# When the weights of an expert's place are asked for, in the expert loop of a two-layer decoder trunk

## What was changed

The three matrices of a place are asked for in one call, which waits for the down product of place e - 4, and the order on the queue becomes gate, up, down of place e, then gate, up, down of place e + 1. Nothing else differs.

```diff
@@ -549,14 +549,7 @@
                 chosen = {}
                 for e in range(FIXED, E):
                     chosen[e] = sp.value_load(ids[0:1, e - FIXED:e - FIXED + 1], min_val=0, max_val=E - 1)
-                    if e < NSLOT:
-                        load_expert(l, e, e % 4, chosen[e])
-                        continue
-
-                    load_expert(l, e, e % 4, chosen[e], parts="gu")
-                    if e > NSLOT:
-                        load_expert(l, e - 1, (e - 1) % 4, chosen[e - 1], parts="d")
-                load_expert(l, E - 1, (E - 1) % 4, chosen[E - 1], parts="d")
+                    load_expert(l, e, e % 4, chosen[e])
                 overflow_sync(sp, l)
```

## The computation

```python
def grouped_moe(h, w_router, b_router, w_gate, w_up, w_down):
    t = h.reshape(b * s, d)                       # 512 x 1024
    ...                                           # top-2 experts of one group for each token
    for e in range(N_EXPERTS):                    # 16
        hid = jax.nn.silu(t @ w_gate[e]) * (t @ w_up[e])          # 1024 x 256 each
        out = out + gates[:, e:e + 1] * (hid @ w_down[e])         # 256 x 1024
```

## Where the time went without the edit

| what | value |
|---|---|
| median of 3 runs | 661.55 us (661.39 to 662.57) |
| profiled execution's own time | 660.03 us |
| its span | 658.3 us |
| TensorE (PE) busy | 618.1 us (94%) |
| VectorE (DVE) busy | 352.5 us (54%) |
| chain that ended last | PE 81%, DVE 11%, DMA 4% |
| DMA moved | 203.37 MB, mean 309 GB/s |
| weight transfers | 512.0 KB each; landing 8.6 to 16.1 us (medians) after issue |

### Its profile

One profiled execution on the slowest core, in us unless ns is written; L12 is line 12 of the kernel. 1 busy time (PEld: TensorE's weight loads), 2 busy tenths in 40 slices (PEclk: granted clock), 3 DMA queues, 4 the chain that ended last, 5 costly groups with the idle time before them and its releaser, 6 DMA issues.

```text
span 658.3 us, 8101 instructions
## 1 busy us (share of the span) xinstructions
PE 618.1 (94%) x2775; PEld 316.4 (48%) x2775; DVE 352.5 (54%) x704; ACT 164.9 (25%) x413; POOL 89.5 (14%) x77
## 2 busy tenths in 40 slices
PE   4999999999999996899999999999699999999994
PEld 3455544444444443455544454368345554445442
DVE  3206497979997656865423132264796432313216
ACT  5100322323333322212112121142421211212113
POOL 0020000100000104122313211000122121321100
PEclk9999999999999998999999999999899999999998
DMA  8999986798788887799999999583779999999954
GB/s 317 363 363 352 384 300 235 237 382 299 261 308 298 327 292 234 251 407 374 342 350 358 336 338 311 186 320 151 256 247 405 378 354 339 371 346 332 320 166 166
DMA packets 68327, 203.37 MB, mean 309 GB/s; under 512 B 9449, under 2 KB 18781, under 8 KB 68284
## 3 DMA queue, kind: packets, MB, share of 16 engines
q1 hardware_dynamic: 58980, 183.63, 75.2%
q0 software_dynamic: 8656, 18.49, 11.3%
q10 hardware_dynamic: 648, 0.71, 0.3%
HBM read 189.90 MB, written 22.59 MB: 323 GB/s over the span
## 4 chain that ended last, share of the span: by engine, by line
PE 81%; DVE 11%; DMA 4%; issue 2%; ACT 1%; ACTq 0%; DVEq 0%; POOLq 0%
PE ps L1945 18%; PE psY L1763 12%; PE psY L1981 10%; PE ps L1934 7%; PE psY L1823 4%; PE psY L1976 4%; PE psA L1919 3%; PE psY L1665 2%; PE psA L1665 2%; PE psA L1823 2%; DVE acc L991 2%; PE ps L2030 2%; DMA work<-xhat_dram,work 1%; PE ps L1638 1%; PE ps L1682 1%
## 5 line engine op out<-in xcount | busy, mean ns | idle before, releaser
L1945 PE MATMUL ps<-ring,work 128*128 128x512 f32 x288 | 128.0, 595 | 0.0
L991 DVE SCALAR_TENSOR_TENSOR acc<-adaw,cond,acc 128x1024 f32<-128x1024 f32 x70 | 89.9, 1285 | 9.4 <-DMA adaw<-in_w_ada_dram 7.5
L1945 PEld LDWEIGHTS ps<-ring,work 128*128 128x128 f32 x288 | 53.9, 190 | 65.7 <-issue 65.7
L1763 PE MATMUL psY<-xu,ring 128*128 128x512 f32 x192 | 85.3, 598 | 0.0
L1449 DVE TENSOR_TENSOR work<-work,ps 128x256 f32<-128x256 f32 (+1 forms) x32 | 11.9, 372 | 128.3 <-ACT work L894 106.2
L894 ACT ACTIVATE work<-ps 128x256 f32<-128x256 f32 (+1 forms) x32 | 11.0, 344 | 232.9 <-PE ps L1945 164.6
L1981 PE MATMUL psY<-ring,work 128*128 128x512 f32 x144 | 64.8, 592 | 0.0
L1763 PEld LDWEIGHTS psY<-xu,ring 128*128 128x128 f32 x192 | 35.6, 190 | 43.6 <-issue 43.4
L656 POOL DMA_INDIRECT h_dram<-work x20 | 33.1, 1656 | 153.2 <-DVE work L1482 75.7
L1482 DVE SCALAR_TENSOR_TENSOR work<-psY,work,gbc 128x512 f32<-128x512 f32 x40 | 28.2, 747 | 33.2 <-PE psY L1981 33.2
L887 ACT ACTIVATE work<-psA,modc,scl 128x128 f32<-128x128 f32 x96 | 36.1, 456 | 36.3 <-PE psA L1919 36.3
(11 more groups left out here) (274 smaller groups left out, 748.5 us busy)
## 6 DMA issues: line engine op xcount, KB each, us to landing
adaw<-in_w_ada_dram SPq DMA_DIRECT2D x84, 512.0 KB, 5.4
ring<-in_w_gate_dram SPq DMA_DIRECT2D x48, 512.0 KB, 8.7
ring<-in_w_up_dram SPq DMA_DIRECT2D x48, 512.0 KB, 16.1
ring<-in_w_down_dram SPq DMA_DIRECT2D x48, 512.0 KB, 11.4
xu<-in_w_gate_dram SPq DMA_DIRECT2D x16, 512.0 KB, 8.6
xu<-in_w_up_dram SPq DMA_DIRECT2D x16, 512.0 KB, 16.1
xu<-in_w_down_dram SPq DMA_DIRECT2D x16, 512.0 KB, 15.1
work<-in_w_ada_dram SPq DMA_DIRECT2D x12, 512.0 KB, 9.9
```

The costliest lines, as they stand in the source:

```text
L991: dve.scalar_tensor_tensor(total, adaw[:, n % ABUF, :], cond[:, k:k + 1], total if k else brow[:, :], ALU.mult, ALU.add).then_inc(mac_step, 1)
L1763: ins = pe.matmul(bank, wt, uT[:, k, :], start=(k == 0), stop=(k == KD - 1))
L1945: ins = pe.matmul(gu_ps[j % 2][:, :].rearrange("p (a f) -> p a f", a=2), xgT[:, col_buf(e), k, :], w_gu(j % 4)[:, :, k, :], start=(k == 0) ...
```

## Forecast, written ahead of the run

It took TensorE to set the pace in the expert loops, with transfers nearly as long. About 1 us lost in each layer, on 661.4 us, gave 663.5 us, range 660.4 to 668.5.

## Timing with the edit

The edit cost 2.0% of the run time.

The changed kernel takes 674.0 us (median of 4 runs, 672.74 to 676.1) against 661.47 us (4 runs beside it): ratio 1.0198, 95% interval 1.0172 to 1.0224, so about 13.1 us slower (0.0198 x 661.47). The prediction was 663.5 us, range 660.4 to 668.5: the direction held, the size did not.

The account below looks back on a forecast made before the run.

Parts of the forecast that it names:

- TensorE sets the pace before, and no product ends on a weight transfer: Expert loops: TensorE's places follow with gaps under a microsecond, none ending on a weight transfer; transfers nearly as long as products.
- Held-back requests let the queue run dry at places 4 to 7, which loses about 6 us of lead: First layer: later gate and up requests leave the queue dry a microsecond or two before each place; some 6 us lost.
- The lead cannot be won back: After place 7 in the first layer: the DMA is the slower side and cannot win back the some 6 us.
- Down of place 14 ahead of gate and up of place 15 costs another 3.4 us: End of the first layer's loop: down of place 14, now ahead in the queue, delays place 15's gate and up by 3.4 us.
- Gate and up of place 15 landed at about 404 us before, 11 us ahead of their use: First layer, kernel before: landing by about 404 us, counted back from 411 us; TensorE wants them at 415.5 us.
- "just in time": Place 15, first layer, changed kernel: gate and up land at 414 us against 415.5 us, a margin of about 1 or 2 us.
- the forecast's own sum: Place 15's gate and up, first layer: 404 + 3.4 + 6 = 414 us, set against the margin of 11 us.
- A stall would come at place 15, for about 1 us in each layer: End of each layer's expert loop: about 1 us lost, by a stall on place 15 or a later reload.
- A later scatter delays the reload of h: End of a layer: weights end some 6 us later, over the last additive scatter, which the reload of h waits for.

## Review

### Why the direction was right and the size wrong

The main cause: gate and up of the last places land about 9 us later against the loop's own time, the kernel before had 0.9 us to spare at place 15, and so TensorE, which had not waited for expert weights, waits 10.4 us for them in the profiled execution; two products behind such waits run 4.3 us longer, for the most part at half the clock. With about one sixth of a place's bytes left out and the late request kept, the time is back at 660.06 us (ratio 0.9991, interval 0.9977 to 1.0004) and no expert product waits.

- **TensorE sets the pace before, and no product ends on a weight transfer.** Right: none of the kernel's expert products waited for weights. But that does not show slack: at places 8 to 12 of the first layer there were 7 to 12 us, at place 15 there was nearly none.
- **Held-back requests let the queue run dry at places 4 to 7, which loses about 6 us of lead** (lead is the time by which weights land ahead of their use). Right in size: down of place 15, the last weights of the first layer, landed at 428.2 us instead of 420.9 us, 6.5 us later than the loop's own 0.8 us explain. That it came so near is in part luck: the forecast reckoned it at place 7, landed at 329 us before and 336 us after, which fits its up (327.0 and 336.0 us) but not its down, which landed at 340.8 and 340.4 us. From 290 to 330 us the DMA moved 2.1 MB less than before, 6.8 us at its mean rate of 309 GB/s. Running dry is only about 3 us of that: the DMA share dips around the late requests (0.72 at 288 to 290 us, 0.75 at 312 to 314 us, against 1.02 before in both), but its mean over the 40 us falls only from 1.03 to 0.95; why the rest went more slowly stays open. The loss is not tied to those places. With them asked for in the old way and the later ones in the new way, the DMA share fell to 0.75 at 320 to 330 us instead, and the kernel took 668.61 us.
- **The lead cannot be won back.** Too strong: with places 4 to 7 asked for in the new way and places 8 to 15 as before, up of place 9 was 6.2 us late against the loop's own time and up of place 15 3.7 us. That was not enough: the kernel still took 668.36 us, and place 15 still waited 2.4 us.
- **Down of place 14 ahead of gate and up of place 15 costs another 3.4 us.** Right in size where it was tried alone, in the first layer: this one swap in the kernel before landed up of place 15 at 418.2 us instead of 414.6 us, 0.6 us of it the loop's own, and cost about 3 us in time (663.18 us, ratio 1.0049). For all places the order alone, in which gate and up also went out some microseconds later, cost about 8 us (669.04 us), the later request in the old order, in which down also went out later, about 15 us (676.39 us), both together 13 us.
- **Gate and up of place 15 landed at about 404 us before, 11 us ahead of their use. This is the step that failed.** It was counted back from the moment at which the DMA share falls (about 411 us), as if all weights had landed then. They had not: up of place 15 went out at 395.7 us and took 18.9 us, to 414.6 us, and the product began at 415.50 us. The delay was forecast as 9.4 us and measured as 9.0 us (9.8 less the 0.8 us by which the loop was later); it was set against a margin of 11 us where there were 0.9 us. So a forecast of "just in time" became a wait in nearly full size. With 0.9 us in place of 11 the forecast's own sum gives 8.5 us a layer; place 15's product started 8.3 us later in the first layer than the loop's 0.8 us explain, and some 7 us more in the second.
- **A stall would come at place 15, for about 1 us in each layer.** Wrong, and a consequence of that step. Places 13 and 14 had 6.3 and 3.6 us to spare and were late too. The last three places are half places: before, TensorE went on from place 13 to 14 and 15 after 8.5 and 6.2 us, while their up landed 11.2 and 8.9 us apart, so that the margin shrinks towards the end. Place 13, the first of these three, takes most of the wait (3.18 us and 3.38 us in the two layers); each wait pushes the products behind it back and so gives their weights time, which is why 14 waits only 0.24 us or not at all.
- **What was not in the sum: the clock.** After those two waits the same product took 5.44 and 6.43 us instead of 3.80 us, with the granted clock at 0.50 in the second. "TensorE: Matmul & The Clock Gate" of the Trainium skill, in Part 1, has the clock gate follow how busy the engine has lately been; the trace agrees, as the clock was full in every stretch that was read of the loops before, where TensorE hardly paused. Of the 4.3 us only about 1 us counts, an estimate from the landings: in the first layer place 15 had to wait for its weights in any case, and in the second places 14 and 15 had 2.4 and 1.1 us to spare behind the slow product.
- **A later scatter delays the reload of h.** Not seen: VectorE's sum into h waited on TensorE in both kernels, for 6.8 us in all.

The part of the error that counts can be read from the trace of the kernel before alone: each transfer's issue plus its own time to landing, held against the start of the product that uses it.

### What to carry to other kernels

A request that waits for nothing on the page may still be just in time: measure the slack of a prefetch by the landing of its last transfer against the start of its first use, at the place with the least, and not by the DMA share. Where transfers take about as long as the work that hides them, a load must go out as soon as its own part of the slot is free, and what is needed first must go first; joining the parts under the latest of their waits loses a lead that the places behind it gave back only in part here. Undoing one part of such a change need not return that part's share of the loss, as both draw on one lead: with the request as before and the new order about 8 of the 13 us stayed, with the late request and the old order all of them.

### What the hardware showed that was not expected

- The DMA share falls long before the last transfer lands. Before, it was 0.46 from 410 to 415 us, with 152 GB/s, while up of place 15 landed at 414.6 us and down of place 15 at 420.9 us: on average the 16 engines were busy less than half of the time while these transfers were still under way. That some engines had finished and others lagged is likely but not shown: the trace does not name the engines. "DMA: Bandwidth & Descriptors" of the Trainium skill, in the section on why a DMA increments its semaphore by 16, says that the engines of one transfer finish independently and that all 16 increments are needed; the late landings agree with that.
- A wait of 2.5 to 3.2 us may or may not cost the clock. With places 4 to 7 asked for in the old way and the rest in the new way, place 15's product took 5.28 us after a wait of 2.48 us in the second layer; with the new order alone it took 5.39 us after 2.47 us in the first. In the changed kernel it took 3.85 us after 2.69 us, and with the later request in the old order place 13's product took 3.85 us after a wait of 3.21 us in the second layer.
